# Two early weight chunks loaded in halves, a longer warm-up and a moved ones matmul in an eight-core decoder layer

### What does this kernel compute?

```python
h = rms_norm(x, g_mix)
z = h @ w_in                     # columns: gMLP u, gMLP v, q, k, v, gate_A, gate_B
q, k = rotary(q, pos), rotary(k, pos)
y_a = spatial_gate(u, vg, w_s, b_s)
y_b = swa_prompt(q, k, v, sinks)     # a block of 128 queries sees its own and the previous 128 keys
x = x + (sigmoid(ga) * (y_a @ w_pa) + sigmoid(gb) * (y_b @ w_pb)) @ w_o
x = x + conv_ffn(rms_norm(x, g_ffn), prefix, w_up, conv_w, conv_b, w_down)
```

### Which lines change?

The loads of weight chunks 1 and 2 are each issued as two transfers of 512 KB with a semaphore of their own, and TensorE waits for each half ahead of the 8 matmuls that use it. The number of warm-up matmuls goes from 10 to 15. The ones matmul over the sum of squares of Xp moves from between the two halves of the K/V chunk's second pass to behind it.

```diff
-WARM_UP = 10
+WARM_UP = 15
...
-    w0_in = sem("w0_in")
+    half_in = [sem(f"half_in{i}") for i in range(3)]
...
-        sp.dma_start(W[:, 0, 0:CH // 2], w_first[0]).then_inc(w0_in, 16)
+        sp.dma_start(W[:, 0, 0:CH // 2], w_first[0]).then_inc(half_in[0], 16)
         load_x(1)
         sp.dma_start(W[:, 0, CH // 2:CH], w_first[1]).then_inc(w_in[0], 16)
-        load_w(1)
-        load_w(2)
+        for c in (1, 2):
+            sp.dma_start(W[:, c, 0:CH // 2], w_all[c - 1][:, 0:CH // 2]).then_inc(half_in[c], 16)
+            sp.dma_start(W[:, c, CH // 2:CH], w_all[c - 1][:, CH // 2:CH]).then_inc(w_in[c], 16)
...
-        pe.wait_ge(w0_in, 16)
-        for h in range(2):
-            if h:
-                wait_w(C_Q)
-            for k in range(KT):
-                pe.wait_ge(h0_rdy, k + 1)
-                last = whole(C_Q, h * KT + k, half(0, h), gained(k), k == 0, k == KT - 1)
-        last.then_inc(w_used, 1)
-        pe.wait_ge(ss_done, 1)
-        MM(PS[:, 7, 0:T], ones[:, :], ssum[:, 0:T], start=True, stop=True).then_inc(stat_done, 1)
-        pair(C_Q + 1, 1, gained)
-        wait_w(C_KV)
+        for c in (C_Q, C_Q + 1):
+            for h in range(2):
+                pe.wait_ge(*((half_in[c], 16) if h == 0 else (w_in[c], 16)))
+                for k in range(KT):
+                    pe.wait_ge(h0_rdy, k + 1)
+                    last = whole(c, h * KT + k, half(c, h), gained(k), k == 0, k == KT - 1)
+            last.then_inc(w_used, 1)
+            if c == C_Q:
+                pe.wait_ge(ss_done, 1)
+                MM(PS[:, 7, 0:T], ones[:, :], ssum[:, 0:T], start=True, stop=True).then_inc(stat_done, 1)
 
         for first_k, c in ((1, slice(0, T)), (KT + 1, slice(T, TK))):
             for h in range(2):
+                pe.wait_ge(*((half_in[C_KV], 16) if h == 0 else (w_in[C_KV], 16)))
                 for k in range(KT):
                     pe.wait_ge(h0_rdy, first_k + k)
                     last = whole(C_KV, h * KT + k, PS[:, 2 + h, c], H0[:, k, c], k == 0, k == KT - 1)
-                if first_k > 1 and h == 0:
-                    pe.wait_ge(ss_done, 2)
-                    MM(PS[:, 6, T:TK], ones[:, :], ssum[:, T:TK], start=True, stop=True).then_inc(stat_done, 1)
         last.then_inc(w_used, 1)
+        pe.wait_ge(ss_done, 2)
+        MM(PS[:, 6, T:TK], ones[:, :], ssum[:, T:TK], start=True, stop=True).then_inc(stat_done, 1)
```

### What does the profiler show before the change?

How to read it: one execution, slowest core, us unless ns; L and a number is a source line. 1 busy time by engine, 2 the same in 40 slices (tenths; PEclk the granted TensorE clock), 3 DMA queues, 4 the chain that set the end, 5 groups by cost and what they waited for, 6 DMA issues and landing times.

```text
span 218.2 us, 6323 instructions; the slowest of 8 cores (215.2 to 218.2 us)
## 1 busy us (share of the span) xinstructions
PE 206.2 (94%) x2688; PEld 201.0 (92%) x2688; DVE 178.8 (82%) x335; ACT 161.2 (74%) x266; POOL 39.1 (18%) x68
## 2 busy tenths in 40 slices
PE   7789999999999997999999999999999999999990
PEld 6679997999799997999999999999999999999980
DVE  2436769989879988966699979999989999899744
ACT  3137756999896828458498799799988995888541
POOL 1043030011180000000022322515444121000000
PEclk9699999999999999999999999999999999999997
DMA  6999999999999999999979999999999999994302
GB/s 112 287 322 315 322 350 326 342 337 343 329 347 323 350 329 329 324 311 306 335 257 315 314 324 339 342 320 335 353 336 351 323 342 341 323 344 191 113 3 98
DMA packets 10927, 65.48 MB, mean 300 GB/s; under 512 B 1366, under 2 KB 2287, under 8 KB 3474
## 3 DMA queue, kind: packets, MB, share of 16 engines
q1 hardware_dynamic: 10750, 65.05, 89.7%
q10 hardware_dynamic: 148, 0.02, 0.1%
HBM read 63.85 MB, written 1.21 MB: 298 GB/s over the span
## 4 chain that ended last, share of the span: by engine, by line
PE 73%; DMA 15%; DVE 4%; ACT 4%; issue 2%; SPq 1%; DVEq 0%
PE PS L848 29%; DMA W<-in_every 15%; PE PS L853 13%; PE PS L855 13%; PE PS L854 13%; PE PS L917 2%; ACT Wh L327 2%; ACT Qsw L356 1%; DVE Wl L565 1%; DVE ssum L616 1%; PE PS L960 1%; PE PS L946 1%; DVE MG L744 1%; ACT sq L363 0%; DVE MG L758 0%
## 5 line engine op out<-in xcount | busy, mean ns | idle before, releaser
L565 DVE SCALAR_TENSOR_TENSOR Wl<-W,Wh 128x2048 f16<-128x2048 f32 x40 | 92.4, 2321 | 5.0 <-ACT Wh L327 4.9
L327 ACT ACTIVATE Wh<-W 128x2048 f16<-128x2048 f32 x40 | 75.6, 1901 | 10.6 <-DMA W<-in_every 10.4
L848 PE MATMUL PS<-H,W 128*128 128x131 f32 (+1 forms) x608 | 73.7, 280 | 3.3 <-DMA W<-in_every 3.1
L848 PEld LDWEIGHTS PS<-H,W 128*128 128x128 f32 x608 | 71.4, 193 | 4.0 <-DMA W<-in_every 3.5
L855 PE MATMUL PS<-Hh,Wl 128*128 128x131 f16 x336 | 59.8, 221 | 0.0
L853 PE MATMUL PS<-Hh,Wh 128*128 128x131 f16 x336 | 59.8, 223 | 0.0
L854 PE MATMUL PS<-Hl,Wh 128*128 128x131 f16 x336 | 59.8, 220 | 0.0
L853 PE MATMUL PS<-Gh,Wh 128*128 128x131 f16 x192 | 33.9, 223 | 0.0
L855 PE MATMUL PS<-Gh,Wl 128*128 128x131 f16 x192 | 33.9, 221 | 0.0
L854 PE MATMUL PS<-Gl,Wh 128*128 128x131 f16 x192 | 33.9, 220 | 0.0
L853 PEld LDWEIGHTS PS<-Hh,Wh 128*128 128x128 f16 x336 | 32.6, 97 | 1.2 <-ACT sig L409 0.8
(11 more groups left out here) (209 smaller groups left out, 283.2 us busy)
## 6 DMA issues: line engine op xcount, KB each, us to landing
W<-in_every SPq DMA_DIRECT2D x58, 1024.0 KB, 13.2
W<-in_every SPq DMA_DIRECT2D x2, 512.0 KB, 6.9
X<-in_every SPq DMA_DIRECT2D x2, 262.0 KB, 4.8
out_y<-X SPq DMA_DIRECT2D x2, 262.0 KB
Xp<-in_every SPq DMA_DIRECT2D x1, 512.0 KB, 15.5
ws<-in_every SPq DMA_DIRECT2D x1, 512.0 KB, 18.4
out_gm_prompt<-vn SPq DMA_DIRECT2D x1, 256.0 KB
convsb<-in_every SPq DMA_DIRECT2D x1, 144.0 KB, 18.2
```

The source lines that it names most:

```text
L327: A(Wh[:, s % NH, :], W[:, c % NW, :], ACT.Copy, scale=W_UP).then_inc(hi_done, 1)
L565: STT(Wl[:, s % NH, :], W[:, SPLIT[s] % NW, :], W_UP, Wh[:, s % NH, :], ALU.mult, ALU.subtract)\
L848: return MM(out, W[:, c % NW, blk(i)], x, start=first, stop=last)
```

### What were the times without the change?

| what | value |
|---|---|
| median time, 3 runs | 219.53 us |
| the profiled execution's own time | 220.01 us |
| its span (core 6, the slowest) | 218.2 us |
| spans of the eight cores | 215.2 to 218.2 us |
| TensorE busy | 206.2 us (94%) |
| VectorE busy | 178.8 us (82%) |
| ScalarE busy | 161.2 us (74%) |
| DMA moved | 65.48 MB, 300 GB/s over the span |

### What was expected?

TensorE was taken to wait for data and clock in the first 26 us, then on full DMA engines, and to be full from 104 us. The sum: 219.5 less about 1.5, given back about 1.0, is 219.0 us, range 217.9 to 219.8.

### Did it help?

New time over old: 1.0076, so slower.

The change made the kernel slower: 221.66 us (median of 4 runs, 221.16 to 221.94) against 219.58 us for the kernel before in the same measurement. The ratio is 1.0076, with a 95% interval of 1.0041 to 1.011. In some executions of the experiments further down, the cores of one die ran at a mean granted clock of 0.81 to 0.94 and took much longer; such executions are left out of all times, and a mean over cores takes in only cores with a mean clock over 0.965, save for landings of the first 30 us, which were over before any such fall.

A forecast was written before the change was run, and what follows sets the result against it.

The forecast's parts named there:

- the longer warm-up removes most of the idle time ahead of the first chunk and the slow clock behind it: Start of TensorE: fifteen warm-up matmuls instead of ten fill most of 2.05 us idle; most of 1.9 us slow clock goes.
- chunk 1 starts near 12.3 instead of 13.88 us: TensorE's second weight chunk: waiting for only half a chunk, about 1.5 us of transfer, lets its matmuls start earlier.
- TensorE is 1.2 to 1.6 us earlier at 26 us: End of the opening stretch: warm-up, halved loads and moved ones matmul together put TensorE 1.2 to 1.6 us ahead.
- What the halving does to the stream of transfers: Weight loads at the start: half a chunk taken as about 1.5 us of transfer, with no cost in the sum.
- way to the other side: Strongest slower case: smaller transfers and later ones matmul delay Xp's landing and the root by 0.5 us each, giving 220.3 us.
- The early gain is given back at 80 us behind a full queue: Weight transfer landing at 80.56 us: earlier buffers only lengthen the full DMA queue; about 1.0 of 1.5 us is given back.
- The delay is passed on where a gain is not: Full DMA queue: late Xp and root, 0.5 us each, are passed on through it, unlike a gain, giving 220.3 us.
- two delays of 0.5 us: Early part: landing of Xp and the root each pushed 0.5 us by smaller transfers and the later ones matmul.

### Why was the prediction wrong?

The forecast was 219.0 us, a small gain mostly given back. Measured were 221.66 us against 219.58 us, 0.76% slower. The main cause is the way in which the halves of weight chunks 1 and 2 are read: rows of 4 KB that lie 8 KB apart in HBM. Every later transfer is delayed by it. With these halves packed in HBM, each in one piece, and all else of the change kept, the kernel took 1.0023 of the time before, while the change as it is took 1.0102 on the same chip; the intervals (1.0001 to 1.0045, and 1.007 to 1.0134) do not touch.

- That the longer warm-up removes most of the idle time ahead of the first chunk and the slow clock behind it: right in the main. Before, four of eight cores stood at half clock for 3.4 to 6.8 us between 7 and 15 us; after, none did, though three cores still waited 0.6 to 1.0 us for the first chunk. In a run with whole loads and the longer warm-up one core still fell to half clock, at 11 us.
- That chunk 1 starts near 12.3 instead of 13.88 us: half of it on the core that the forecast was read from (core 6), 13.15 us. There TensorE waited 1.03 us for the second half of the first chunk, and so spent what the clock had given. The mean of the eight cores went from 13.75 to 12.58 us.
- That TensorE is 1.2 to 1.6 us earlier at 26 us: right on core 6, where the first matmul behind the K/V chunk started at 24.10 instead of 25.46 us; in the mean of the cores it was 24.16 instead of 25.29 us. From there the late transfers take the lead away. At the transposes near 32 us it is 0.9 us (31.61 against 32.50 us).
- What the halving does to the stream of transfers: this is the step that failed. The prediction took half a chunk as half the time and gave the split no price in its sum, and only 0.5 us in its way to the other side. Chunk 2 landed 1.08 us later, chunk 5 1.16 us later, chunk 20 0.87 us later. The loads in halves alone, without the longer warm-up and the moved ones matmul, cost 0.61%; with the loads whole and the rest kept, the mean span of the cores was that of before within 0.13%. Neither the packet size nor the count of transfers explains it: whole transfers in 4 KB packets landed chunk 5 only 0.2 to 0.4 us later than in 8 KB packets, and the change with packed halves, which has the doubled transfers too, is only 0.23% above the time before.
- The early gain is given back at 80 us behind a full queue: right that it is given back, wrong where. It was gone at 34 us (the second group of K by Q matmuls starts at 34.36 us in the mean of the cores, against 34.35 us before), at the wait for the gelu of `gvT`, which stands on ScalarE behind the landing of chunk 5. Chunk 5 lands, 1.91 us of split, 1.28 us of table load and 0.61 us of gelu follow (core 7), and no earlier matmul can shorten that. The prediction did not look at what TensorE meets next after the part that the change touches.
- The idle time at this new wait (0.2 to 1.2 us) cost the clock on some cores: at 0.50 for 3.4 or 6.8 us, which, at half speed, is 1.7 or 3.4 us of work. Three matmuls put into that wait kept the clock on all cores and the kernel still took 1.0072 of the time before, so the clock is not the whole of the loss. How large a part it is stays open.
- The delay is passed on where a gain is not: this was named as the way to the other side, at 220.3 us. The mechanism held: the transfers stay 0.7 to 1.3 us late to the end, in a stream whose DMA engines have a busy share near 1 up to 80 us. Of its two delays of 0.5 us, that of Xp measured 1.15 us; the ones matmul for the root came 0.57 us later (23.75 against 23.18 us), but with whole loads, where it is moved too, no time was lost. The 220.3 us were also too low because the metric is the slowest core: in a second measurement of both kernels the mean of the cores rose by 1.1 us (217.28 to 218.41 us) and the time by 2.4 us (220.25 to 222.64 us). In the profiled execution of the change a core with late transfers (220.2 us) and one that lost its clock (219.7 us) stand at the top, and the next, at 218.3 us, lost its clock too; the other five ended at 216.1 to 217.4 us, four of them earlier than before.

The Trainium skill, page "Perfetto Trace Analysis", section "DMA Optimizations", says that splitting transfers may bring the end forward if the DMA engines are generally idle. The trace before has a DMA share of 0.99 to 1.01 in each stretch from 8 us to 80 us on the slowest core, so the condition was not met, and the measured time agrees. That section also says that small transfers, under 2 KB, have a significant overhead each; the packets here are larger, and two megabytes of 4 KB instead of 8 KB packets cost 0.2 to 0.4 us.

Why rows 8 KB apart are read more slowly is open: nothing tried here looks into the memory. In the four traces with such rows the two cores of each neighbouring pair differed by 9 to 48 GB/s from 8 to 20 us (27 on average), against at most 5 GB/s with packed halves, so the neighbour may have a part in it; that is not shown. The packed halves also lie in a tensor of their own. A copy of the two chunks in the old order of rows, read from such a tensor, would tell the place from the distance, and was not run.

### What carries over to other kernels?

When a load is split so that work can start sooner, lay the pieces out in memory so that each is read in one run (here that undid most of the loss, though it brought no gain: 1.0023), and look at the landing of the transfers behind it, not only at the start of the work before it. In a stream that is already full, as this one, most of a lost microsecond of transfer stays to the end, while an engine sent ahead runs only to the next wait that hangs on a landing; find that wait before the gain is counted. With eight cores the slowest decides, so a cost that falls on some cores moves the time more than the mean of the cores (2.4 against 1.1 us here).

### What did the runs show of the hardware?

- With two transfers per chunk and rows of 4 KB at a distance of 8 KB, the eight cores moved 288 to 325 GB/s between 8 and 20 us at a DMA share of 0.98 to 1.02; with the same rows packed it was 310 to 316 GB/s on every core, at 0.97 to 0.99. A full share of busy time did not mean that the same bytes moved.
- In that stretch the two cores of each neighbouring pair were 9 to 48 GB/s apart, 27 on average, with rows at a distance of 8 KB (16 pairs in four traces), 0 to 5 GB/s with packed rows (4 pairs in one trace), and 1 to 19, 7 on average, with whole loads (12 pairs in three traces).
- Loads into 64 partitions moved 220 to 249 GB/s in that stretch, at a share of 1.01 to 1.03.
- After idle times of 0.57, 0.74, 0.84, 1.03 and 1.18 us inside a full stretch TensorE's granted clock fell to 0.50 for 3.4 or 6.8 us; after others of 0.67, 0.73 and 0.91 us it stayed at 1.00. The length of the idle time alone did not decide.
